# Attention's value products one step later, with reordered merge, score and position jobs

## The diff under test

Value products (`o`) run two steps behind `s`, and log beta has a fifth buffer. Query and key projections alternate by head pair; each pair's scores wait for that pair's own norms, and the last key norm stands behind the second score job. The first merge weights go to other places, are loaded once the last scores are made, and are split beside the last two `s` jobs. Gate products stand ahead of branch products in column block 0 and in the second half of block 7. Conditioning slices are summed one for each merge job up to the 48th and two from there on; `a2` jobs follow at fixed places. The output weights come in four loads with a semaphore each. The position jobs follow the first job of the shared expert, not the third.

```diff
@@ -37,7 +37,7 @@
 RING = 6
-LAG_S, LAG_O = 3, 1
+LAG_S, LAG_O = 3, 2
 BIG = 3.0e38
@@ -139,7 +139,7 @@
         n_lo = [part(2 * BANK * r, 2, BANK, of=keep_low) for r in range(3)]
-        a_lb = [part(A, 2, BANK) for A in (A_QK + 6144, A_QK + 7168, A_W, A_W + 1024)]
+        a_lb = [part(A, 2, BANK) for A in (A_QK + 6144, A_QK + 7168, A_W, A_W + 1024, A_W + 2432)]
         later_r, upto_r = triangles[:, 0:P], triangles[:, P:2 * P]
@@ -147,8 +147,8 @@
         mg_w = [{"gs": part(a, KD, P), "gh": part(b, KD, P), "bs": part(c_, 4, P), "bh": part(d, 4, P)}
-                for a, b, c_, d in ((A_W + 3072, A_W, A_W + 2432, A_W + 1024),
-                                    (A_HG + 4096, A_HG + 5120, A_HG + 6144, A_HG + 6656))]
+                for a, b, c_, d in ((A_HG + 4096, A_HG + 5120, A_HG + 6144, A_HG + 6656),
+                                    (A_W + 3072, A_W, A_W + 2432, A_W + 1024))]
@@ -269,7 +269,8 @@
         g_hi_ready, g_lo_ready = sem("gate_weights_high"), sem("gate_weights_low")
-        merged, wo_in, g2_in = sem("merged"), sem("wo_in"), sem("g2_in")
+        merged, g2_in = sem("merged"), sem("g2_in")
+        wo_in = [sem(f"wo_in{q}") for q in range(4)]
         xr_in = [sem(f"xr_in{t}") for t in range(TT)]
@@ -319,7 +320,7 @@
-        spare = [(kind, cc, half) for kind in ("sq", "sk") for cc in range(PAIRS) for half in range(2)]
+        spare = [(kind, cc, half) for cc in range(PAIRS) for kind in ("sq", "sk") for half in range(2)]
@@ -360,8 +361,6 @@
             proj(*spare.pop(0))
-        job(*pend.pop(0))
-
@@ -375,20 +374,26 @@
                 job("z", m + LAG_S)
+            if m + LAG_S == 1:
+                job(*pend.pop(0))
             if m >= LAG_O and m - LAG_O < NS:
                 job("o", m - LAG_O)
+        merge_order = []
         for dc in range(KD):
-
-
-            order = [(kind, half) for half in range(2) for kind in ("bs", "bh", "gs", "gh")]
-            if dc == KD - 1:
-                order.sort(key=lambda kh: kh[0] in ("bs", "bh"))
-            for i, (kind, half) in enumerate(order):
-                job("mg", kind, dc, half)
-                if i == 3 and dc:
-                    job("a2", dc - 1)
-        job("a2", KD - 1)
+            for half in range(2):
+                branch = [("bs", dc, half), ("bh", dc, half)]
+                gates = [("gs", dc, half), ("gh", dc, half)]
+                gates_first = dc == 0 or dc == KD - 1 and half == 1
+                merge_order += gates + branch if gates_first else branch + gates
+        NM = len(merge_order)
+        ada_done = [min(KD * KD, max(m + 1, 2 * m - 46)) for m in range(NM)]
+        a2_after = {4 * g + 3: b for b, g in enumerate((2, 4, 6, 8, 10, 12, 13, 14))}
+        for m, mj in enumerate(merge_order):
+            job("mg", *mj)
+            if m in a2_after:
+                job("a2", a2_after[m])
         first_merge = {dc: min(n for n, j in enumerate(jobs) if j[0] == "mg" and j[2] == dc) for dc in range(KD)}
+        last_merge = {dc: max(n for n, j in enumerate(jobs) if j[0] == "mg" and j[2] == dc) for dc in range(KD)}
         for t in range(TT + 3):
@@ -401,7 +406,7 @@
             job(*j)
-            if n == 2:
+            if n == 0:
                 job("pos")
@@ -512,13 +517,11 @@
-            def load_ada_slices(b):
-                for k in range(KD):
-                    u = KD * b + k
-                    if u >= 2:
-                        sp.wait_ge(a2_slice, u - 1)
-                    c0 = 2 * D + BANK * b
-                    sp.dma_start(a2_w[u % 2], ada_v[:, k, c0:c0 + BANK]).then_inc(a2_in[u % 2], 16)
+            def load_ada_slice(u):
+                if u >= 2:
+                    sp.wait_ge(a2_slice, u - 1)
+                c0 = 2 * D + BANK * (u // KD)
+                sp.dma_start(a2_w[u % 2], ada_v[:, u % KD, c0:c0 + BANK]).then_inc(a2_in[u % 2], 16)
@@ -531,25 +534,30 @@
-            wait_filled(sp, "pj", *chunks[-1], 1)
-            load_merge(0, ("gs", "bs"))
+            wait_filled(sp, "z", NS - 1)
+            load_merge(0)
             sp.wait_ge(p_ready, NS)
             wait_filled(sp, "o", NS - 1)
-            load_merge(0, ("gh", "bh"))
             load_merge(1)
             sp.dma_start(part(A_HG + 8192, 4 * D), b_ada[0:1, 2 * D:6 * D].to_broadcast([P, 4 * D])
                          ).then_inc(bada_in, 16)
-            for dc in range(KD):
-                load_ada_slices(dc)
-                if dc + 2 < KD:
-                    wait_filled(sp, "mg", "gh", dc, 1)
+            issued = 0
+            for m in range(NM):
+                while issued < min(KD * KD, ada_done[m] + 2):
+                    load_ada_slice(issued)
+                    issued += 1
+                dc = m // 8
+                if m % 8 == 7 and dc + 2 < KD:
+                    sp.wait_ge(filled, last_merge[dc] + 1)
                     load_merge(dc + 2)
             sp.wait_ge(a2_slice, KD * KD)
             sp.dma_start(g2b, norm2_g[0:1, :].to_broadcast([P, D])).then_inc(g2_in, 16)
             wait_filled(sp, "mg", "gh", KD - 1, 1)
-            sp.dma_start(wo, w_out[0].rearrange("(k p) n -> p k n", p=P)).then_inc(wo_in, 16)
+            for q in range(4):
+                sp.dma_start(wo[:, 2 * q:2 * q + 2, :], w_out[0].rearrange("(k p) n -> p k n", p=P)[:, 2 * q:2 * q + 2, :]
+                             ).then_inc(wo_in[q], 16)
             for t in range(TT):
@@ -718,8 +726,8 @@
                     hp, g, jb, q, c0, diag = steps[j[1]]
-                    if j[1] == 0:
-                        pe.wait_ge(qk_ready, 4 * PAIRS)
+                    if j[1] == 0 or steps[j[1] - 1][0] != hp:
+                        pe.wait_ge(qk_ready, 4 * (hp + 1))
                     for hh in range(2):
@@ -748,7 +756,7 @@
                         last = mm(ps[6 + turn % 2][p0:p0 + DH, c0:BANK], vtok[:, jb, DH * h:DH * h + DH],
-                                  a_lb[m % 4][:, hh, c0:BANK], q == 0, jb == 0, True)
+                                  a_lb[m % 5][:, hh, c0:BANK], q == 0, jb == 0, True)
                 elif kind == "a2":
@@ -773,10 +781,11 @@
                     _, t, half = j
-                    if t == 0 and half == 0:
-                        pe.wait_ge(wo_in, 16)
-                        pe.wait_ge(merged, 2 * KD)
+                    if t % (TT // 2) == 0 and half == 0:
+                        pe.wait_ge(merged, 2 * KD - (t == 0))
                     for k in range(KD):
+                        if t == 0 and half == 0 and k % 2 == 0:
+                            pe.wait_ge(wo_in[k // 2], 16)
                         last = mm(pb[:, :], mT[:, k, P * t:P * t + P], wo[:, k, BANK * half:BANK * half + BANK],
@@ -952,8 +961,6 @@
                 pb = bank(n)
-                if n == first_merge[0]:
-                    wait_filled(act, "o", NS - 1)
                 if j == ("pt", "i", 0):
@@ -966,11 +973,10 @@
                         chunk_w_high(ci + 2)
-                if kind == "mg" and n == first_merge[j[2]]:
+                if kind == "mg" and j[2] and n == first_merge[j[2]]:
                     dc = j[2]
                     act.wait_ge(mg_in[dc % 2], 64 * (dc // 2 + 1))
-                    if dc:
-                        wait_filled(act, "mg", "gh", dc - 1, 1)
+                    wait_filled(act, "mg", "gh", dc - 1, 1)
                     act.copy(g_hi["gs"], mg_w[dc % 2]["gs"]).then_inc(g_hi_ready, 1)
@@ -1017,13 +1023,14 @@
-                        idx = 2 * (cc + (PAIRS if which == "sk" else 0)) + half
+                        idx = 4 * cc + 2 * (which == "sk") + half
                         if idx >= 2:
                             act.wait_ge(qk_ready, idx - 1)
                         else:
                             act.wait_ge(pad_out, 16)
-                        late = which == "sk" and cc >= 2
-                        wait_emptied(act, where["otr", HEADS_HG - (1 if late else 2), 1])
+                        act.wait_ge(o_sum, 2 * (HEADS_HG if which == "sk" and cc >= 2 else HEADS_HG - 1))
+                        if which == "sk" and cc == 1:
+                            wait_emptied(act, where["otr", HEADS_HG - 2, 1])
                         dst = qT if which == "sq" else kT
@@ -1057,6 +1064,10 @@
                         stick_weights(j[1])
+                    if j[1] >= NS - 2:
+                        g = "gs" if j[1] == NS - 2 else "gh"
+                        act.wait_ge(mg_in[0], 64)
+                        act.copy(g_hi[g], mg_w[0][g]).then_inc(g_hi_ready, 1)
                 elif kind == "o" and j[1] in turn_last:
@@ -1294,8 +1305,8 @@
                     wait_filled(dve, "s", m - 2)
-                if m >= 4:
-                    wait_filled(dve, "o", m - 4)
+                if m >= 5:
+                    wait_filled(dve, "o", m - 5)
                 ins = dve.scalar_tensor_tensor(nlk, z, 0.0, e, ALU.max, ALU.add)
@@ -1505,7 +1516,8 @@
                     dve.wait_ge(guess, guess_no[n] + 1)
```

(24 more changed lines are left out.)

## The computation

```python
def rms_norm(x, g):
    return x * lax.rsqrt(jnp.mean(x * x, -1, keepdims=True) + EPS) * g

for l in range(L):                                   # one layer, T = 1024 rows of D = 1024
    shift1, scale1, gate1, shift2, scale2, gate2 = split(silu(c) @ w_ada[l] + b_ada[l], 6)
    h = rms_norm(x, norm1_g[l]) * (1 + scale1) + shift1
    sb_q, sb_k, sb_v, hg_f, hg_i, hg_q, hg_g, g_sb, g_hg = split(h @ w_in[l])
    q, k = rms_norm(heads(sb_q, 8), ...), rms_norm(heads(sb_k, 8), ...)   # 8 heads of 64
    # stick-breaking attention, per head:
    z = q @ k.T * dh ** -0.5
    log_beta = log_sigmoid(z)
    log_keep = where(strict, log_beta - z, 0)
    after = cumsum(log_keep, reverse=True) - log_keep
    o_sb = where(strict, exp(log_beta + after), 0) @ v
    o_hg = hgrn2_chunkwise(hg_q, hg_f, hg_i, hg_g, ...)                   # 4 heads of 128
    merged = sigmoid(g_sb) * (o_sb @ w_branch_sb[l]) + sigmoid(g_hg) * (o_hg @ w_branch_hg[l])
    x = x + gate1 * (merged @ w_out[l])
    h2 = rms_norm(x, norm2_g[l]) * (1 + scale2) + shift2
    ffn = swiglu(h2, shared expert) + routed_experts(h2, top 8 of 64 experts)
    x = x + gate2 * ffn
```

## The kernel as it stood

| | |
|---|---|
| median of 3 runs | 2522.04 us (2518.39 to 2522.16) |
| the profiled execution: its own time, its span | 2515.95 us, 2514.0 us |
| busy over the span: PE, DVE, ACT, POOL | 91%, 70%, 53%, 39% |
| share of the chain that ended last: PE, DVE, DMA, issue, ACT, POOL | 71%, 7%, 6%, 6%, 6%, 4% |
| mean granted clock of TensorE | 0.965 of full |
| attention | 475 to 664 us |
| merge | 669 to 981 us |
| output projection, its first product to the first of the shared expert | 998 to 1141 us |
| gather of the first expert tile begins | about 1275 us |

### One profiled run, no edit

One profiled execution on the slowest core, in us unless ns is written; L12 is line 12 of the kernel. 1 busy time (PEld: TensorE's weight loads), 2 busy tenths in 40 slices (PEclk: granted clock), 3 DMA queues, 4 the chain that ended last, 5 costly groups with the idle time before them and its releaser, 6 DMA issues.

```text
span 2514.0 us, 34665 instructions
## 1 busy us (share of the span) xinstructions
PE 2288.3 (91%) x10332; PEld 1717.0 (68%) x10332; DVE 1755.8 (70%) x1942; ACT 1329.7 (53%) x1704; POOL 981.6 (39%) x614
## 2 busy tenths in 40 slices
PE   2899989888899987999659999999999999999997
PEld 2787767544466654455248788887888888888886
DVE  7214656688532331366549999999999999999997
ACT  4214443588510110110137787777777787787775
POOL 1000000277300010112845656656556555555555
PEclk9899999899999998998879999999999999999999
DMA  7021101000233334210537886698887735533344
GB/s 270 17 67 34 42 26 51 13 1 1 84 101 88 101 92 160 88 40 12 201 99 265 276 276 176 186 318 291 256 254 252 226 98 166 179 100 117 102 128 126
DMA packets 138748, 338.18 MB, mean 135 GB/s; under 512 B 30208, under 2 KB 77312, under 8 KB 115904
## 3 DMA queue, kind: packets, MB, share of 16 engines
q1 hardware_dynamic: 99824, 269.82, 29.9%
q0 software_dynamic: 38864, 67.55, 12.0%
HBM read 542.04 MB, written 77.79 MB: 247 GB/s over the span
## 4 chain that ended last, share of the span: by engine, by line
PE 71%; DVE 7%; DMA 6%; issue 6%; ACT 6%; POOL 4%; SPq 0%; DVEq 0%; POOLq 0%; ACTq 0%
PE ps L626 66%; PE ps L828 4%; ACT tmp L903 3%; POOL slot_table L1804 3%; DMA out_rows<-region,tmp 2%; ACT region L903 1%; DMA region<-in_w_ada 1%; DMA gate_up<-in_w_e_up 1%; DVE tmp L1233 1%; PE ps L846 1%; DVE gate_up_parts L1665 1%; DVE gate_parts L1473 1%; DVE rows_low L1659 1%; DMA region<-in_w_out 1%; DMA region<-in_w_e_down 0%
## 5 line engine op out<-in xcount | busy, mean ns | idle before, releaser
L626 PE MATMUL ps<-gate_up_parts,rows_high 128*128 128x512 f32 x2032 | 643.3, 398 | 14.3 <-DVE rows_low L1659 14.3
L1665 DVE TENSOR_TENSOR gate_up_parts<-gate_up,gate_up_parts 128x2048 fp32r<-128x2048 f32 x256 | 580.7, 2309 | 1.3 <-ACT gate_up_parts L1109 1.2
L1109 ACT CAST gate_up_parts<-gate_up 128x2048 fp32r<-128x2048 f32 x256 | 476.4, 1913 | 44.6 <-DMA out_rows<-region 39.0
L626 PE MATMUL ps<-region 128*128 128x512 f32 (+10 forms) x1584 | 443.6, 491 | 55.3 <-DMA region<-in_w_out 13.7
L626 PEld LDWEIGHTS ps<-gate_up_parts,rows_high 128*128 128x128 f32 x2032 | 375.4, 190 | 90.6 <-issue 13.0
L626 PE MATMUL ps<-gate_up_parts,rows_low 128*128 128x512 f32 x1016 | 400.1, 394 | 0.0
L626 PEld LDWEIGHTS ps<-region 128*128 128x128 f32 (+3 forms) x1584 | 188.5, 175 | 282.8 <-issue 220.8
L1828 POOL DMA_INDIRECT out_rows<-region,tmp x127 | 262.8, 2069 | 209.9 <-issue 90.2
L1839 POOL TENSOR_TENSOR down_low<-region,down_high 128x1024 fp32r<-128x1024 f32 x127 | 309.3, 2436 | 8.4 <-issue 3.1
L1817 POOL DMA_INDIRECT region<-h_rows,tmp x128 | 136.7, 1068 | 308.0 <-PE ps L828 262.0
L1124 ACT CAST down_high<-region 128x1024 fp32r<-128x1024 f32 x254 | 253.7, 1049 | 0.8 <-DMA region<-in_w_e_down 0.8
(11 more groups left out here) (260 smaller groups left out, 3566.3 us busy)
## 6 DMA issues: line engine op xcount, KB each, us to landing
gate_up<-in_w_e_gate SPq DMA_DIRECT2D x128, 1024.0 KB
gate_up<-in_w_e_up SPq DMA_DIRECT2D x128, 1024.0 KB
region<-in_w_e_down SPq DMA_DIRECT2D x127, 1024.0 KB
region<-in_w_in SPq DMA_DIRECT2D x36, 512.0 KB, 4.2
region<-in_w_ada SPq DMA_DIRECT2D x64, 256.0 KB, 2.7
region<-in_w_ada SPq DMA_DIRECT2D x4, 2048.0 KB, 16.3
region<-in_x SPq DMA_DIRECT2D x16, 512.0 KB, 15.7
out_rows<-region SPq DMA_DIRECT2D x9, 512.0 KB, 2.6
```

The lines of the kernel that those rows point to most:

```text
L626: return pe.matmul(o, l, r, start=start, stop=stop, skip_group_check=skip)
L1109: act.copy(gu_hi[b][:, :, ks, :], e_gu[b][:, :, ks, :]).then_inc(w_hi, 1)
L1665: dve.tensor_tensor(gu_lo[b][:, :, ks, :], e_gu[b][:, :, ks, :], gu_hi[b][:, :, ks, :].bitcast(F32), ALU.subtract).then_inc(w_lo, 1)
```

## On the chip

New time over old: 0.9846, so faster.

| | before | after |
|---|---|---|
| median of 4 runs, us | 2522.1 (2518.39 to 2523.42) | 2482.6 (2478.26 to 2486.74) |
| ratio to before | 1 | 0.9846, 95% interval 0.9825 to 0.9866 |
| the profiled execution, its own time and span, us | 2515.95, 2514.0 | 2486.74, 2485.0 |
| mean granted clock | 0.965 | 0.968 |

The kernel is 39.5 us faster. The forecast was 2489 us. The profiled executions differ by only 29.2 us, since that of before was 6 us under its median and that of after 4 us over. So the time is best read by stages. A stage has its own spread: the four profiles whose program is the same from merge to the shared expert (after, position jobs late, value products one step behind, last norm first) took 450.1 to 457.6 us for it.

What follows compares the result with a forecast made beforehand. The prediction gave 71% of the chain to PE, with attention near full on PE, DVE and ACT. Terms of -5 -9 -6 +2 -9 -6 summed to -33 us, from 2522 to 2489 us, range 2473 to 2504.

Steps and rivals of the forecast that it cites:

- Two score products ahead of the last key norm: Entry to attention: most of PE's 7.0 us wait for the last normalized keys is hidden, vector work remains; minus 5 us.
- Value products one step later: Attention: value products find the exponentials ready, but ACT and DVE are nearly full themselves; minus 9 us.
- Merge weights loaded and split beside the last steps: Entry to merge: the 5.2 us wait for branch weights goes, as they are ready before the last steps end; minus 6 us.
- Last column: Merge: DVE sums eight conditioning slices before the splits, about 15 us against some 5 us of branch products; plus 2 us.
- Output weights: Output projection: load starts about 5 us before PE is through, quarters overlap the first tile's products; minus 9 us.
- Positions: Before the slot scatters: two products of about 3.8 us fewer stand ahead, but PE waits for the mask; minus 6 us.
- The expert loop is untouched: Expert loop, half of the span: the change does not touch it.
- The way to a slower kernel: Last two columns: doubled slice loads make DVE delay evacuation 25 us, attention gives nothing, clock falls; 2530 us, chance slower 0.03.

Runs made afterwards that it cites:

- position jobs late: The changed kernel with the position jobs put back behind the third job of the shared expert; median 2486.51 us, ratio to before 0.9875.
- value products one step behind: The changed kernel with value products one step behind the sums over keys again, five buffers kept; median 2485.15 us, ratio to before 0.9857.
- last norm first: The changed kernel with the last key norm put back ahead of the first score product; median 2474.8 us, ratio to before 0.9814.

## Afterwards

### Why the prediction was right in its sum, and where its terms were not

The main cause: the kernel became 39.5 us faster (2522.1 to 2482.6 us, ratio 0.9846) mainly in two places behind attention. From the first matmul of merge to the shared expert the profile falls from 471.9 to 456.4 us, because PE's wait for the output weights fell from 13.7 to 0.6 us and a wait of 1.5 us for the last conditioning slice went. From there to the first gathered rows it falls from 139.3 to 125.5 us, because two products left the way of the positions (moving these jobs alone in the kernel before gave 11.6 us). Together they are 29 us. The work up to merge gave 7.5 us in that profile, and some 10 in four variants that keep the later value products; the profile had a clock of 0.53 from 490 to 500 us, where these four had 0.95 to 1.00. The forecast of 2489 us, 33 us less, had the sign and nearly the size, but its terms missed on both sides and cancelled; that the sum came so near is in part luck.

- **Two score products ahead of the last key norm hide the wait of 7.0 us, minus 5.** This step failed. The norm product had to wait 6.3 us until DVE had read the first scores, and the next score product 4.3 us for the norm. With the norm put back in front alone, the third score product started 1.9 us sooner and merge at 658.6 us, against 658.1 to 658.7 us in three variants with the norm behind. The 1.9 us were lost again where the clock was lower: with the norm in front, as in the kernel before, it was 0.50 from 480 to 490 us, and 0.78 to 0.81 in those three. I had looked at the job's place in the list and not at its place in PSUM: the norm product is written to bank 0, which the first scores hold. The Trainium skill, "Perfetto Trace Analysis", section "Matmuls", advises to rotate independent groups through different banks so that reading one overlaps the next; the 6.3 us agree, as the price of a group that had to wait for another's bank to be read.
- **Value products one step later, minus 9 us in attention.** The mechanism was right, and the size too large. PE's wait for exponentials fell from 13.5 to 1.3 us, but a pair of heads only from 45.1 to 43.5 us. With value products put back to one step behind alone, merge started 5.2 to 5.8 us later than in four variants with two. PE, DVE and ACT are busy 161, 160 and 154 of 180 us afterwards, and PE's waits for DVE's reads of the scores stayed (11.4 us before, 11.9 after, between 478 and 656 us): the chain there runs through ACT, DVE's keep terms and POOL's splits.
- **Merge weights loaded and split beside the last steps, minus 6 us.** Too large. The wait of 5.2 us went. But a copy on ACT (0.94 us) and a split on DVE (1.24 us) stand now twice in the chain of the last two steps. With the value products put back to one step behind and the early weights kept, the last pair of heads with the entry to merge took 49.7 us, against 52.6 in the kernel before: 2.9 us.
- **Last column, plus 2 us for doubled slices.** Nearly right. I compared 15 us until the split weights are ready with 5 us of branch products. They were 16.4 us (925.9 to 942.3) and 7.0 us, and the wait rose from 8.1 to 9.4 us. What I overlooked is that doubling the slices takes the gain away: with one slice for each merge job to the end and the column order kept, the wait there was 1.3 us.
- **Output weights, minus 9 us.** The mechanism was right, and the size too small. The whole wait of 13.7 us and a further gap of 1.5 us for the last slice went, down to 0.6. The load was issued at 968.0 us, when the last gate product ended, and PE had 7.0 us of branch products left, where I had said 5. The quarters hid 5.4 to 6 us more: with one wait for all four PE waited 6.0 us. That the slices no longer hold the load was worth 7.5 us (with slices summed evenly waits of 6.0 and 1.5 us came back), and cost 8 us at the last column: with slices even, merge to shared expert took 454.9 us, against 450.1 to 457.6 us with doubled ones. Merge and output weights together gave 15.5 us where I had said 7. Beside the new column order the doubling gave nothing; the quarters gave 5.4 to 6 us. That the column order gave most of the rest is argued from the wait at the last column (8.1 us before, 1.3 us with even slices) and not shown: no run changed that order alone, and none doubled the slices with the old one.
- **Positions, minus 6 us.** Too small by half. I took a product of the shared expert for 3.8 us and expected PE to wait for the mask. The row of 48 records over 22.86 us is three jobs of eight matmuls, so each matmul leaves two records and a job takes 7.6 us. Two of them are 15 us, the one job left just covers the time until the mask (PE waited 0.4 us for it in one variant, and not in the changed kernel), and the positions start 13.6 us sooner. The kernel before with that edit alone took 11.6 us less (ratio 0.9953, 0.9937 to 0.9969). The Trainium skill, "FP8 and Floating Point Precision", section "TensorE Precision Notes", counts four passes for true float32. The trace agrees in the ratio: 16 records over 7.03 us are 0.88 us for each plain matmul, against 0.23 us between the starts of the rounded ones of the gates, 3.8 times as much.
- **The expert loop is untouched.** Right, as far as can be told. It took 1234.0 us in the profile before and 1241.7 us after, and 1237.1 us with the position jobs alone moved in the kernel before. In six profiles of the changed kernel and its variants it took 1239.6 us on average, in two with the old merge 1235.6 us. Whether the change costs the loop some 4 us these single executions do not tell.

The way to a slower kernel, DVE holding evacuation back 25 us, did not come: only the splits waited.

The sum by terms was -5 -9 -6 +2 -9 -6. Measured it is about 0, -5.5, -3, then -15.5 for merge and output weights, and -12 to -14, and a further -2 us up to the end of the query and key projections, at 463.2 us in place of 465.4, which the forecast left out; it is put down to their new order, but no run changes that order alone. These terms are from one or a few profiles each, and with a spread of some 3 us in attention and 6 us by the clock they are not exact.

### What to carry to other kernels

Before a job is moved ahead of another, look at which bank it takes and who must have read it, not only at what it computes. Count the records of a matmul against the loop in the code before a duration is taken from a row: a job here was twice as long as the row seemed to say. Where two streams share one engine in order, as slices and splits do on DVE, finishing the first sooner may only move the wait: here it gave 7.5 us at one place and cost 8 us at another. A load waited for in parts gave 5.4 to 6 us.

### What the runs showed of the hardware

The granted clock fell in seven of the eight profiled executions in the stage of small products and transposes before the shared expert, and not in the eighth. In the changed kernel it fell between 1100 and 1110 us (mean clock 0.58, PE busy 7.15 of 10 us, after 9.71 in the 10 us ahead), and stood at 0.50, which is 1.2 GHz, in the next:

```profile
1110.00:1120.00 10.00, 9.23 (x36) 7.75 (x36) 8.85 (x47) 2.90 (x5) 0.00 (x0) 0.50 0.00 1
```

The variant with the position jobs late, the same program up to there, kept 1.00, which is 2.4 GHz, though PE had been busy only 7.62 and 8.38 of 10 us in the two windows ahead:

```profile
1110.00:1120.00 10.00, 10.00 (x25) 4.46 (x24) 8.87 (x51) 0.60 (x1) 0.00 (x0) 1.00 0.00 1
```

From 980.5 and 977.5 us, where both have the last quarter of the output weights, to the shared expert they took 137.3 and 130.8 us: 6.5 us more for the same jobs, all of it behind 1096.9 and 1093.8 us, where the clock differs, as much as several parts of this change. The Trainium skill, "TensorE: Matmul & The Clock Gate", section "What's actually happening", says that the gate knows only two states and that where it switches varies from run to run of one kernel; these two rows agree.
